# Two attention layers at the end of a fused kernel: rotary halves by ScalarE copies, index scores among the query units, slots in a new order

**Profile.** How to read it: one execution, slowest core, us unless ns; L and a number is a source line. 1 busy time by engine, 2 the same in 40 slices (tenths; PEclk the granted TensorE clock), 3 DMA queues, 4 the chain that set the end, 5 groups by cost and what they waited for, 6 DMA issues and landing times.

```text
span 1778.7 us, 27161 instructions
## 1 busy us (share of the span) xinstructions
PE 1583.5 (89%) x9838; PEld 1313.2 (74%) x9838; DVE 916.8 (52%) x1945; ACT 470.1 (26%) x1170; POOL 1030.6 (58%) x1700
## 2 busy tenths in 40 slices
PE   5988888769999979949989999899999989777999
PEld 3766446457777768837988877779998978556999
DVE  6544662455555510055665777824457578754051
ACT  2244563312222200022222223231122233322110
POOL 6432303548888868838765544346888555222685
PEclk8999889889999989979988999899999899878999
DMA  5211000212222222312221111112222211110223
GB/s 209 62 53 36 13 1 25 71 36 94 92 85 94 94 71 95 95 48 83 82 68 60 60 60 48 48 49 78 84 84 72 62 58 60 36 36 25 72 84 107
DMA packets 35494, 119.55 MB, mean 67 GB/s; under 512 B 5056, under 2 KB 5696, under 8 KB 35136
## 3 DMA queue, kind: packets, MB, share of 16 engines
q1 hardware_dynamic: 34096, 115.73, 20.1%
q10 hardware_dynamic: 1296, 2.40, 0.4%
HBM read 116.02 MB, written 2.10 MB: 66 GB/s over the span
## 4 chain that ended last, share of the span: by engine, by line
PE 74%; DVE 12%; ACT 5%; POOL 5%; issue 3%; DMA 1%; SPq 0%; POOLq 0%; DVEq 0%; ACTq 0%
PE ps L568 60%; POOL wlo L519 3%; PE ps L581 3%; PE ps L935 2%; PE ps L721 2%; PE ps L981 2%; DVE score L1903 2%; PE ps L655 2%; PE ps L851 2%; DVE score L1902 1%; POOL whi L515 1%; ACT probs L1157 1%; ACT probs L1386 1%; DVE tmp L1473 1%; PE ps L582 1%
## 5 line engine op out<-in xcount | busy, mean ns | idle before, releaser
L515 POOL TENSOR_SCALAR whi<-raw 128x256 fp32r<-128x256 f32 x768 | 325.3, 450 | 558.1 <-PE ps L568 558.0
L568 PE MATMUL ps<-hh,whi 128*128 128x512 f32 (+2 forms) x1736 | 575.1, 331 | 50.9 <-DVE hl L1717 21.4
L519 POOL TENSOR_TENSOR wlo<-raw,whi 128x256 fp32r<-128x256 f32 x768 | 611.2, 826 | 16.0
L568 PE MATMUL ps<-hl,whi 128*128 128x512 f32 (+2 forms) x1736 | 565.3, 326 | 0.0
L568 PE MATMUL ps<-hh,wlo 128*128 128x512 f32 (+2 forms) x1736 | 564.0, 325 | 0.0
L568 PEld LDWEIGHTS ps<-hh,whi 128*128 128x128 f32 x1736 | 335.7, 193 | 108.8 <-DVE hl L1717 22.2
L568 PEld LDWEIGHTS ps<-hh,wlo 128*128 128x128 f32 x1736 | 335.7, 193 | 25.6
L568 PEld LDWEIGHTS ps<-hl,whi 128*128 128x128 f32 x1736 | 335.6, 193 | 24.0
L581 PE MATMUL ps<-const,probs 128*128 128x128 f32 x360 | 69.6, 320 | 48.0 <-ACT pts L1402 39.9
L581 PEld LDWEIGHTS ps<-const,probs 128*128 128x128 f32 x360 | 44.4, 159 | 76.6 <-ACT pts L1402 46.3
L568 PE MATMUL ps<-plain_high,whi 128*128 128x264 f32 (+2 forms) x320 | 93.0, 291 | 0.5 <-issue 0.4
(11 more groups left out here) (288 smaller groups left out, 2475.9 us busy)
## 6 DMA issues: line engine op xcount, KB each, us to landing
raw<-in_w SPq DMA_DIRECT2D x208, 512.0 KB, 3.4
x<-in_x SPq DMA_DIRECT2D x4, 512.0 KB, 7.4
out<-x SPq DMA_DIRECT2D x8, 256.0 KB, 4.7
cw_k<-in_cw1k SPq DMA_DIRECT2D x1, 1024.0 KB, 5.4
cw_v<-in_cw1v SPq DMA_DIRECT2D x1, 1024.0 KB, 7.3
const<-in_const ACTq DMA_DIRECT2D x1, 528.0 KB, 8.4
pT<-in_p ACTq DMA_DIRECT2D x1, 512.0 KB, 4.8
poolw<-in_poolw ACTq DMA_DIRECT2D x2, 256.0 KB, 3.3
```

The source lines that it names most:

```text
L515: ins = pool.tensor_scalar(whi[s][:, c:c + PIECE], raw[s][:, c:c + PIECE], 1.0, 0.0, ALU.mult, ALU.add)
L519: ins = pool.tensor_tensor(wlo[s][:, c:c + PIECE], raw[s][:, c:c + PIECE], whi[s][:, c:c + PIECE].bitcast(F32), ALU.subtract)
L568: mm = pe.matmul(out, lhs, rhs, start=start and n == 0, stop=stop and n == 2)
```

**Starting point.**

| what | value |
|---|---|
| three runs | 1781.2, 1780.8, 1783.17 us; median 1781.2 |
| profiled execution, its own time and its span | 1780.47 us, 1778.7 us |
| PE, PEld busy | 1583.5 us (89%), 1313.2 us (74%) |
| DVE, ACT, POOL busy | 916.8 us (52%), 470.1 us (26%), 1030.6 us (58%) |
| mean granted TensorE clock | 0.938 |
| chain that ended last, by engine | PE 74%, DVE 12%, ACT 5%, POOL 5%, issue 3% |

**Reference program.**

```
h = rms_norm(x, g);  proj = h @ w_in
q, k, v, gate_a, u_b, gate_b, q_idx, k_idx, w_idx, merge = split(proj)
rope(x) = x * cos + concat(-x[32:], x[:32]) * sin      # per head of 64
q = rope(rms_norm(q));  k = rope(rms_norm(k));  q_idx = rope(q_idx);  k_idx = rope(k_idx)
score = sum_h relu(q_idx[h] @ k_idx.T) * w_idx[h]       # index scores, per query tile
keep = the 128 highest visible scores of each query
attn = softmax(q @ k.T * 64**-0.5 over keep) @ v
y_a = (attn * silu(gate_a)) @ w_a
y_b = (pool(u_b) * silu(gate_b)) @ w_b
x = x + (sigmoid(merge_a) * y_a + sigmoid(merge_b) * y_b) @ w_out
```

**Modification.**

- The sine table is multiplied once by minus the row sum of the constant matrix, so that it carries the sign of the rotary halves. The products with that matrix are gone from TensorE. ScalarE copies blocks of 32 partitions into the buffer `swap` instead, four copies a unit: for index queries out of PSUM before the eviction is announced, for queries and keys out of SBUF after it.
- The index scores of tile 1 (`early`) stand behind query units 4 to 7; they use one PSUM bank for each of a pair.
- The value rows are turned through another PSUM buffer, and the two buffers of the query units are exchanged.
- VectorE makes the normed chunks and low parts of `h` one unit ahead of the query sums.
- The lead has the selection of tile 1 first. In layer 0 the first two score pairs come before `ga3`; in layer 1 the whole of tile 2's index scores and selection is in the lead.
- A slot begins with the scores two slots ahead, then weighs the last transposition of the slot before, and has one unit after each of its transpositions. The index scores of later tiles follow, then the units left. The selection is spread over other slots, by cost. The reads of the finished attention (`a_high`, `low_out`) come one slot later.

The core of the diff (`...` marks what is left out):

```diff
+        swap = sb("swap", [P, 2, T], F32, swaps)
...
-            lead = [("ga", 0)] + one[0:2] + [("ga", 1)] + one[2:7] + [("ga", 2)] + one[7:10] + [("ga", 3)] + one[10:]
+            early, rest = side_steps(1)[0:HEADS // 2], side_steps(1)[HEADS // 2:]
+            score_first = [("qk", 0), ("qk", 1)]
             if l < LAYERS - 1:
-                units = {0: ("mg0", "mg1"), 1: ("gb0", ""), 2: ("ub0", "mg2"), 3: ("mg3", "pm0"), 4: ("gb1", "mg4"),
...
-                         15: ("mg12", ""), 16: ("mg13", ""), 17: ("mg14", ""), 18: ("mg15", "")}
+                lead = rest + named("ga0 ga1 ga2") + score_first + named("ga3")
+                units = ["mg0 mg1", "gb0", "ub0 mg2", "mg3", "gb1 mg4", "ub1", "mg5", "gb2 mg6", "ub2", "mg7", "gb3 mg8",
+                         "ub3", "mg9", "mg10", "mg11", "mg12", "mg13", "mg14", "mg15", ""]
+                mixed = {3: 0, 6: 1, 9: 2, 12: 3}
                 spans = [(2, 0, 4), (3, 4, 9), (4, 9, 14)]
             else:
-                lead += [("mg", 0)] + two[0:2] + [("mg", 1)] + two[2:6]
-                side[0], side[1] = two[6:9], two[9:]
-                units = {0: ("mg2", ""), 1: ("mg3", "mg4"), 2: ("mg5", ""), 3: ("mg6", "gb0"), 4: ("mg7", ""),
-                         5: ("mg8", "ub0"), 6: ("mg9", ""), 7: ("", "pm0"), 8: ("gb1", "ub1"),
-                         9: ("", "pm1"), 10: ("gb2", "ub2"), 11: ("", "pm2"), 12: ("gb3", "ub3"), 13: ("", "pm3"),
-                         14: ("mg10", "mg11"), 15: ("mg12", "mg13 mg14 mg15")}
-                spans = [(3, 2, 6), (4, 6, 10)]
+                two = side_steps(2)
+                lead = rest + named("ga0") + two[0:1] + named("ga1") + two[1:2] + named("ga2") + two[2:3]
+                lead += named("ga3") + two[3:4] + named("mg0") + two[4:] + score_first + named("mg1")
+                units = ["gb0", "ub0", "mg2", "gb1", "ub1", "mg3", "gb2 mg4", "ub2 mg5", "mg6", "gb3 mg7", "ub3", "mg8",
+                         "mg9 mg10", "mg11 mg12", "mg13", "mg14 mg15"]
+                mixed = {2: 0, 5: 1, 8: 2, 11: 3}
+                spans = [(3, 0, 5), (4, 5, 10)]
...
-                    plain(S0, rot, (qi2, q2)[c >= 4][:, c % 4, :], cols2(l)).then_inc(*tick("q_turned", (l, c)))
...
                 for c in range(1, 8):
-                    free = at("k_raw", l) if c == 1 else at("q_raw", (l, c - 2))
-                    qunit(c, (S1, G)[c % 2], free)
+                    qunit(c, (G, S1)[c % 2], at("q_raw", (l, c - 2)) if c >= 2 else None)
...
-                    rotate(c - 1)
-                rotate(7)
+                    if c > 4:
+                        squares_of(c - 1)
+                    if c == 4:
+                        pe.wait_ge(*at("v_out", l))
+                        pe.wait_ge(*at("q_ready", (l, 3)))
+                    if c >= 4:
+                        index(*plan["early"][c - 4][1])
...
                 for s in range(plan["slots"]):
+                    if s + 2 < plan["slots"]:
+                        qk(s + 2)
                     if s:
                         weigh(last_turn[s - 1])
-                    if s + 2 < plan["slots"] and s:
-                        qk(s + 2)
-                    for f in plan["before"][s]:
-                        fill(f)
...
-                    transpose(turn0)
+                    for turn in range(turn0, last_turn[s] + 1):
+                        transpose(turn)
+                        if turn > turn0:
+                            weigh(turn - 1)
+                        if spacers:
+                            fill(spacers.pop(0))
                     for kind, what in plan["side"][s]:
                         if kind == "index":
                             index(*what)
-                    for turn in range(turn0 + 1, last_turn[s] + 1):
-                        transpose(turn)
-                        weigh(turn - 1)
-                    for f in plan["after"][s]:
+                    for f in spacers:
                         fill(f)
...
+                def swapped(out, src, lo):
+                    for p in range(0, P, 2 * HROT):
+                        for a, b in ((p, p + HROT), (p + HROT, p)):
+                            if len(src.shape) == 3:
+                                ins = act.copy(out[a:a + HROT, lo:T].rearrange("p (a t) -> p a t", a=2),
+                                               src[b:b + HROT])
+                            else:
+                                ins = act.copy(out[a:a + HROT, lo:T], src[b:b + HROT, lo:T])
+                    return ins
...
                     if c < 4:
-                        act.copy(cut2(qi2[:, c, :]), ps).then_inc(*tick("q_raw", (l, c)))
+                        act.copy(cut2(qi2[:, c, :]), ps)
+                        swapped(turned_of(c + 1), ps, c0).then_inc(*tick("q_raw", (l, c)))
                     else:
...
                         act.activation(cut2(q2[:, c - 4, :]), ps, ACT.Copy,
                                        scale=lvec[:, W_QN:W_QN + 1]).then_inc(*tick("q_raw", (l, c)))
+                        act.wait_ge(*at("q_raw", (l, c)))
+                        swapped(turned_of(c + 1), q2[:, c - 4, :], c0).then_inc(*tick("q_turned", (l, c)))
...
-                    dve.tensor_tensor(cut2(b), S0[:, :, 0:nh], cut2(sin), ALU.mult)\
+                    dve.tensor_tensor(b[:, c0:T], turned_of(c + 1)[:, c0:T], sin[:, c0:T], ALU.mult)\
```

More of the change, by code:

```diff
@@ L39 @@
 EPS = 1e-6
+HROT = HD // 2
 PIECE = 2
@@ L208, in build @@
         poolw = sb("poolw", [P, POOL_C, P])
+        swaps = ExitStack()
+        swap = sb("swap", [P, 2, T], F32, swaps)
+        swaps.close()
         ah = sb("ah", [P, 4, T], F32R)
@@ L376, in plan2 @@
+                mixed = {2: 0, 5: 1, 8: 2, 11: 3}
+                spans = [(3, 0, 5), (4, 5, 10)]
+            units = [named(text) for text in units]
             for j, a, b in spans:
-                for n, steps in zip(range(a, b), cut(side_steps(j), b - a)):
+                for n, steps in zip(range(a, b), spread(side_steps(j), b - a)):
                     side[n] += steps
-            flat = [f for f in lead if f[0] in ("ga", "mg")]
-            flat += [f for n in range(slots) for f in before[n] + after[n] if f[0] != "pm"]
+            flat = [f for f in lead if f[0] in ("ga", "mg")] + [f for fs in units for f in fs]
@@ L385, in plan2 @@
             last_turn = {k: n for n, (k, _) in enumerate(turns)}
-            uses = [("relued", step[1]) for step in lead if step[0] == "index"]
-            uses += [("masked", k) for k in range(2)]
+            uses = [("relued", what) for _, what in early]
+            uses += [("relued" if kind == "index" else "masked", what) for kind, what in lead if kind in ("index", "qk")]
             for s in range(slots):
@@ L419, in plan2 @@
                         last[b] = key
-            return dict(tiles=tiles_, pairs=pairs, slots=slots, before=before, after=after, side=side,
-                        lead=lead, order=order, turns=turns, last_turn=last_turn,
+            return dict(tiles=tiles_, pairs=pairs, slots=slots, units=units, mixed=mixed, side=side,
+                        early=early, lead=lead, order=order, turns=turns, last_turn=last_turn,
                         banks=banks, readers=readers)
@@ L914, in fill @@
+                    mm.then_inc(*tick("q_squares", (l, c)))
                 def fill(f):
@@ L985, in weigh @@
                     mm.then_inc(*tick("weighed2", (l, turn)))
[L988 to L995, removed]
+                for k in range(DC):
+                    pe.wait_ge(*at("h_low", (tag, k)))
+                for n, (kind, what) in enumerate(plan["lead"]):
+                    if kind == "index":
+                        index(*what)
+                    elif kind == "qk":
+                        if what == 0:
+                            pe.wait_ge(*at("q_raw", (l, 7)))
+                            pe.wait_ge(*at("q_ready", (l, 7)))
+                        qk(what)
+                    elif kind in ("ga", "mg"):
+                        fill((kind, what))
+                        if (kind, what) == ("ga", 0):
+                            squares_of(7)
                 for s in range(plan["slots"]):
+                    if s + 2 < plan["slots"]:
+                        qk(s + 2)
                     if s:
                         weigh(last_turn[s - 1])
-                    if s + 2 < plan["slots"] and s:
-                        qk(s + 2)
-                    for f in plan["before"][s]:
-                        fill(f)
-                    if s == 0:
-                        qk(2)
-                    turn0 = last_turn[s - 1] + 1 if s else 0
-                    transpose(turn0)
+                    spacers = list(plan["units"][s])
+                    turn0 = last_turn[s - 1] + 1 if s else 0
+                    for turn in range(turn0, last_turn[s] + 1):
[4 more added lines that the diff above has]
+                            fill(spacers.pop(0))
```

(95 more changed lines are left out.)

199 lines of the change are left out of this document (81 added, 118 removed), and 2 rows, old and new, of the table units.

**Outcome.** Faster: a run takes 4.6% less time than it did.

The changed kernel takes 1699.67 us (median of four runs, 1698.84 to 1702.01) against 1782.18 us of the kernel before, measured beside it: a ratio of 0.9540, 95% interval 0.9527 to 0.9553. It is 82.5 us faster, and lies outside the stated range, on the fast side. The profiled execution's own time is 1700.26 us, its span 1698.5 us. TensorE's mean granted clock went from 0.938 to 0.955.

What follows compares the result with a forecast made beforehand. The prediction took TensorE to bound the two last layers wherever it has a unit to run. From 1781 us it subtracted 20 for query stages and 25 for slots, giving 1736 us, with 1712 to 1762 in 8 of 10.

Steps and rivals of the forecast that it cites:

- 25 us for lead and slots: First gate unit to branch product: TensorE's waits partly covered, gaining 8 us in layer 0 and 17 in layer 1, clock included.
- 20 us for the two query stages: Query stages of the two last layers: net gain of some 10 us a layer, 20 in all.
- the size put on the cover: Lead and slots: earlier selection and masking and a unit behind each transposition cover part of TensorE's standing, 8 and 17 us.
- 48 x 3: TensorE in the two last layers: matmuls the prediction counted in one unit of 5.85 us.
- a shorter gap at its end: End of query stage: the wait before the first gate unit falls from 11.3 us to some 5.5, 6 less.
- eight products with the rotary matrix: Query stage, TensorE: about eight rotations of 0.88 us each go, 7 us a layer.
- The swap copies: Query stage, ScalarE: 0.59 us each, nine times four a layer, some 22 us in a mostly idle stage.
- the index scores moved in: Query stage: the first tile's index scores add 3 us there but leave the lead.
- 2 to 3 were allowed: Query stage: ScalarE's swap copies delay the third unit by 2 to 3 us, once.
- the second tile's selection still holds up slot 0 of layer 1: Layer 1's first slot: VectorE's work stays, so this selection still delays the slot; no size given.
- The strongest way to slower: Swaps far over 0.6 us delay sixteen units' evictions 3 us each, thinner end slots uncover VectorE: about 1800 us; slower 0.05.

**Why the prediction was wrong.**

It forecast 1736 us, faster by 45, and the kernel took 1699.7, faster by 82.5. The direction was right; one term of its sum, 25 us for lead and slots, was mis-sized by a factor of three, the other, 20 us for the two query stages, by two the other way, so that the second error hid 10 us of the first.

**The main cause: lead and slots, predicted 25 us, measured 72.** The prediction said that selecting and masking earlier and a unit behind each transposition would cover part of TensorE's waits, 8 us in layer 0 and 17 in layer 1, clock included. From first gate unit to branch product the two layers fell from 277.8 to 250.4 and from 297.8 to 253.0 us. In layer 1 most of TensorE's idle time went (39 to 11 us, 28 of the 45), and with it time at the lower clock: nearly the same matmuls were busy 241.9 instead of 258.7 us, at a mean granted clock of 0.96 instead of 0.90. The waits that fed both were transpositions waiting for ScalarE's copy of the blocks transposed before (30.1 us in layer 1, up to 7.7 us each, and 9.8 in layer 0): the copy stood in ScalarE's program behind reads that waited for VectorE, exponentials first, in slots with no unit between the transpositions.

Runs on the kernel before show what carried this. Units spread evenly over layer 1's slots with the selection earlier, alone, gave 18 us of the whole time, and 9.0 of the 30.1 us of that wait were left; a unit behind each transposition alone gave 10.5 (22.8 left); the exponentials behind ScalarE's copies alone 9 (24.8 left, as the next read ahead of the copies, of the gated attention, then waited for VectorE 69.1 us instead of 4.0). The three together gave 40 us, about their sum, with 0.4 us of that wait left, and layer 1's slots took 199.4 us, against 199.6 in the changed kernel. With ScalarE's reads of the finished attention and of the pooled branch moved later too, it was 46 us (1736.3). So layer 1's slots are accounted for. With a slot's units all put behind its transpositions, the changed kernel took 54 us more, as then ScalarE's copies (0.7 us, 24 times) and VectorE's gating (16.7 us in 5 waits) lie open; with the exponentials put back ahead of the copies it took only 5 more.

The step that failed is the size put on the cover. The prediction counted 56 us of standing in lead and slots and took 25 us of gain from them, slow clock included; measured, 44 us of idle went and 28 us of busy time with it. It read the waits as VectorE's selection, whose work stays, and took them as mostly there to stay too. But VectorE was busy 169 of 298 us in layer 1's lead and slots: it was not full, it waited in a ring with ScalarE and TensorE, each for a result of another. Ahead of the longest wait for a copy, 7.67 us, VectorE was not selecting: it pooled a unit, for which it had itself waited 8.9 us. With units enough in each slot the same VectorE work (166 us) ran under TensorE.

One number of the description and the prediction is wrong, without effect on a sum: a unit is 48 matmuls in all, 16 in each of its three passes, not 48 x 3. The 28 units of a layer's lead and slots are 1344 matmuls in the trace, 448 of each pass, and the 5.85 us are those of 48.

**What the clock gave back.** The prediction's 8 and 17 us for lead and slots were to hold the slow clock behind the waits too. The fall in busy time alone was 11 us in layer 0 and 17 in layer 1, some 2 of them in each the index scores moved into the query stage. In the kernel before, a unit behind a wait took 7.6 to 8.6 us instead of 5.9 to 6.1, several times a layer. The Trainium skill, TensorE: Matmul & The Clock Gate, Part 1: The HAM clock gate, states that the array's clock has two levels, 1.2 and 2.4 GHz, and that the lower is the state after idling. The trace agrees: the first gate unit, which still follows a wait of 4.9 us, takes 8.39 us in the changed kernel at a granted clock of 0.50 over its first 5 us, the third one 5.85 at 1.00.

**Query stages of the two layers, predicted 20 us, measured 10.** Each stage was to gain 10 us: a shorter gap at its end, and eight products with the rotary matrix (0.88 us each) gone from TensorE. The gap between the last query unit and the first gate unit was forecast to fall from 11.3 to 5.5 us; it fell to 6.0. The swap copies were put at 0.59 us each and took 0.58 to 0.62. But the last two of those products, the rotations, lay inside those 11.3 us and were counted a second time among the eight removed, the index scores moved in (2.1 us a layer) were counted as free, since they leave the lead, and TensorE waited 4.5 us in layer 1 (3.1 put down to the units' weights, 1.4 for a finished index query) where 2 to 3 were allowed. The stage fell by 5.8 and 4.5 us.

**Right:** as forecast, the second tile's selection still holds up slot 0 of layer 1, a wait of 7.8 us. The strongest way to slower, that ScalarE's copies delay the eviction of each of sixteen query units by 3 us, did not happen: TensorE's waits in the stage, before its last gap, are 4.1 and 4.5 us in all.

**What stays open.** The kernel before with the three moves and the two later reads took 1736.3 us. The 37 us from there to the changed kernel are, by stage: query stages 10.3, leads 21.4 (36.7 to 27.7 us in layer 0, 65.8 to 53.4 in layer 1), and slots 5.5 (9.1 gained in layer 0, 3.6 lost in layer 1). That the leads are shorter because tile 1's index scores come earlier is argued from the waits (one of 19.2 us in layer 1 became one of 7.8), not shown by a run, nor told apart from the leads' new order. The query stages' change was not run alone either; its 10 us are read from the stage lengths. What shortens layer 0's slots is not settled: later reads, and scores at the slot's start with index scores behind the transpositions, were tried and did not give it (3 us less, and 10 us more); selection spread by cost in layer 0 was not tried.

**What to carry to other kernels.**

Where the bottleneck engine waits at a ring of three engines, look at each of the other engines' programs for what stands ahead of the instruction that it waits for: a copy of 0.4 us was late by 7 because an exponential for two slots later was written first. Look at all that stands ahead: with the exponential alone moved away, the next read took over the wait (69.1 us in a layer). Place independent work inside the ring, at every point where the bottleneck engine would wait, and spread it over all iterations: no part alone gave more than 18 us here, the three together 40. With a removed wait, count the slow clock behind it too: in lead and slots 44 us of idle went here together with 28 us of busy time, some 4 of them moved work.

**What was not expected of the hardware.**

A ScalarE copy of 32 partitions x 512 elements took 579 ns from PSUM and 617 ns from SBUF, one of 128 x 512 from PSUM 600 ns: four copies of a quarter each cost about four times the whole, 21.7 us in layer 1. And the cost of an idle TensorE was more than the idle: in layer 1, 28 us less of waiting came with 17 us less of busy time for nearly the same matmuls, some 2 of them moved to another stage.
